# Two bits per round in the choice of tokens, inside the experts' block, and the scatter-add in three parts

## The chip, the core and the metric

The kernel runs on one core of a Trainium2 chip. The metric is the device time of one launch in microseconds (us). PE is TensorE, PEld its weight load, DVE is VectorE, ACT ScalarE, POOL GpSimd and SP SyncE; an engine's name with a q (SPq) is its DMA queue or its sequencer.

## What is computed

The reference is one layer of a bidirectional encoder over 2064 tokens of width 1024: layer norm, a mixer (windowed attention beside a Fourier branch), layer norm, a mixture of 16 experts, layer norm. The change lies in the mixture, where each expert chooses its 258 best tokens:

```python
def expert_choice_moe(h, w_router, w_gate, w_up, w_down):
    cap = CAPACITY_FACTOR * L // N_EXPERTS            # 258
    aff = jax.nn.softmax(jnp.einsum('bld,de->ble', h, w_router), axis=-1)
    g, idx = lax.top_k(jnp.swapaxes(aff, 1, 2), cap)
    xg = h[bidx, idx]
    a = jnp.einsum('becd,edf->becf', xg, w_gate)
    b = jnp.einsum('becd,edf->becf', xg, w_up)
    y = jnp.einsum('becf,efd->becd', jax.nn.silu(a) * b, w_down)
    y = y * g[..., None]
    return jnp.zeros_like(h).at[bidx, idx].add(y)
```

## The kernel before, in words

The program is a row of blocks that run one after the other, with a barrier of all engines between them: input projection, attention and Fourier, merge (which ends with the router's softmax in `kept["affinity"]`, 17 tiles of tokens by 16 experts), `choose_tokens`, `experts` and `last_norm`.

`choose_tokens` finds, for all 16 experts at once, the threshold that the 258th best affinity sets. Affinities are positive floats, so their bits order as integers do, and the threshold is found bit by bit from the top: 30 rounds in a hardware loop (L1751). In a round DVE sets a bit in a trial (L1753), compares all 272 values of a partition with it (L1755), PE counts over partitions with 17 matmuls against ones (L1715), and DVE keeps the bit where the count is at least 258 (L1759, L1762). Then the tokens above the threshold, and as many equal ones as there is room for, are ranked by matmuls against a triangular matrix (L1720, L1722), which gives each chosen token its slot (`place`, L1786), and DVE splits the affinity into three bf16 parts beside the token number (`fields`, L1788 to L1798). Three small tables are loaded first; DVE waits for them (L1746).

`experts` then runs the 16 experts. Expert `e` has 3 rounds of gate and up and 2 rounds of down, each of two pairs, so 6 steps of gate and up (some 12 us each on PE) and 4 of down. SP loads weights into four slots of a staging buffer (L1914); a slot is loaded anew when ACT has rounded it to its high part (`w_hi`, L2035) and DVE has made the low part (`w_lo`, L2092). Three matmuls (L100 to L102) stand for one product in high precision. ACT's order is written out by hand: `w_hi` of the next pair, then the activation of the features that PE finished, or in the down steps the high part of the next expert's tokens (`x_hi`, L2061) and the copy of outputs (L2056). The first gate matmul of an expert waits for the last `x_lo` (L1973).

The output of expert `e - 1` is turned by PE and scaled by DVE (L2170) in the 6 gate and up steps of expert `e`, a sixth in each. POOL gathers the token rows of expert `e + 1` with three indirect DMAs of 86 rows (L2232) after step 1, and adds the 258 output rows to `total` in memory with three indirect DMAs that accumulate (L2244), after step 5. A small addition (`tick`, L2221) takes the semaphores before each group of DMAs. After the last expert the block ends when all of its scatter-adds have landed (L2258), and `last_norm` loads `total`.

Of the kernel before, what the change touches and what calls it, by code (L numbers as in the profile page):

```python
# [7 lines left out]
F32 = mybir.dt.float32  # L8
F32R = mybir.dt.float32r
BF16 = mybir.dt.bfloat16  # L10
# [1647 lines left out]
BITS = 30  # L1658
FIELDS = 5


def choose_tokens(nc, kept, dram):

    with ExitStack() as stack:
        m = Memory(nc, stack, "top")
        T, E = N_TILES, N_EXPERTS
        by_expert = [P, T, E]
        ones = m.sbuf("ones", [P, P], BF16)  # L1670
        before_in = m.sbuf("before_in", [P, P])
        before = m.sbuf("before", [P, P], BF16)
        ids = m.sbuf("ids", [P, T, 2])
        slots_in = m.sbuf("slots_in", [P, CAP])
        found = m.sbuf("found", [P, E], I32)
        trial = m.sbuf("trial", [P, E], I32)
        bit = m.sbuf("bit", [P, E], I32)
        bit_value = m.sbuf("bit_value", [P, E])
        extra = m.sbuf("extra", [P, E], I32)
        mask = m.sbuf("mask", by_expert, BF16)  # L1680
        above = m.sbuf("above", by_expert, BF16)
        equal = m.sbuf("equal", by_expert, BF16)
        chosen = m.sbuf("chosen", by_expert, BF16)
        rank = m.sbuf("rank", by_expert)
        room = m.sbuf("room", [P, E])
        rest = m.sbuf("rest", by_expert)
        ps_count = m.psum("count_sum", [P, E])
        ps_before = m.psum("before_sum", by_expert)

        loaded = m.sem("loaded")  # L1690
        const_set = m.sem("const_set")
        step = m.sem("step")
        mask_ready = m.sem("mask_ready")
        counted = m.sem("counted")
        sums_done = m.sem("sums_done")
        affinity = kept["affinity"][:].rearrange("p (t e) -> p t e", e=E)
        place, fields = kept["place"], kept["fields"]

        def over_tiles(x):

            return x.unsqueeze(1).to_broadcast(by_expert)

        with nc.Block() as block:
            @block.sync
            def _(sp):
                sp.dma_start(before_in[:], dram["before"]).then_inc(loaded, 16)
                sp.dma_start(ids[:], dram["token_ids"].rearrange("p (t a) -> p t a", a=2)).then_inc(loaded, 16)
                sp.dma_start(slots_in[:], dram["slot_numbers"]).then_inc(loaded, 16)

            @block.tensor  # L1710
            def _(pe):
                def count(of):

                    for t in range(T):
                        last = pe.matmul(ps_count[:], ones[:], of[:, t, :], start=(t == 0), stop=(t == T - 1))  # L1715
                    return last

                def rank_among(of):

                    pe.matmul(ps_before[:], before[:], of[:], start=True, stop=False)  # L1720
                    for t in range(T - 1):
                        last = pe.matmul(ps_before[:, t + 1:, :], ones[:],  # L1722
                                         of[:, t, :].unsqueeze(1).to_broadcast([P, T - 1 - t, E]),
                                         start=False, stop=(t == T - 2))
                    return last

                with pe.Fori(0, BITS) as i:

                    pe.wait_ge(mask_ready, i + 1)
                    count(mask).then_inc(counted, 1)  # L1730

                pe.wait_ge(mask_ready, BITS + 1)
                count(above)
                rank_among(equal).then_inc(sums_done, 1)

                pe.wait_ge(mask_ready, BITS + 2)
                rank_among(chosen).then_inc(sums_done, 1)

            @block.vector
            def _(dve):  # L1740
                dve.memset(ones[:], 1.0)
                dve.memset(found[:], 0)
                dve.memset(bit[:], 1 << (BITS - 1))
                dve.memset(bit_value[:], float(1 << (BITS - 1))).then_inc(step, 1)
                dve.wait_ge(step, 1)
                dve.wait_ge(loaded, 48)  # L1746
                dve.tensor_copy(before[:], before_in[:])
                dve.tensor_copy(kept["slot_numbers"][:], slots_in[:]).then_inc(step, 1)
                dve.wait_ge(step, 2)
                STEPS = 5  # L1750
                with dve.Fori(0, BITS) as i:  # L1751
                    done = STEPS * i + 2
                    dve.tensor_tensor(trial[:], found[:], bit[:], ALU.bitwise_or).then_inc(step, 1)  # L1753
                    dve.wait_ge(step, done + 1)
                    dve.tensor_tensor(mask[:], affinity, over_tiles(trial[:].bitcast(F32)), ALU.is_ge).then_inc(mask_ready, 1)  # L1755
                    dve.tensor_scalar(bit[:], bit[:], 1, None, ALU.logical_shift_right).then_inc(step, 1)

                    dve.wait_ge(counted, i + 1)
                    dve.scalar_tensor_tensor(out=extra[:], in0=ps_count[:], scalar=CAP - 0.5, in1=bit_value[:],  # L1759
                                             op0=ALU.is_gt, op1=ALU.mult).then_inc(step, 1)  # L1760
                    dve.wait_ge(step, done + 3)
                    dve.tensor_tensor(found[:], found[:], extra[:], ALU.bitwise_or).then_inc(step, 1)  # L1762
                    dve.tensor_scalar(bit_value[:], bit_value[:], 0.5, None, ALU.mult).then_inc(step, 1)
                    dve.wait_ge(step, done + 5)
                at = STEPS * BITS + 2
                threshold = over_tiles(found[:].bitcast(F32))
                dve.tensor_tensor(above[:], affinity, threshold, ALU.is_gt)
                dve.tensor_tensor(equal[:], affinity, threshold, ALU.is_equal).then_inc(mask_ready, 1)

                dve.wait_ge(sums_done, 1)  # L1770
                dve.tensor_scalar(room[:], ps_count[:], -1.0, float(CAP), ALU.mult, ALU.add).then_inc(step, 1)
                at += 1
                dve.wait_ge(step, at)

                dve.tensor_tensor(rest[:], ps_before[:], over_tiles(room[:]), ALU.is_lt).then_inc(step, 1)
                dve.wait_ge(step, at + 1)
                dve.tensor_tensor(rest[:], rest[:], equal[:], ALU.mult).then_inc(step, 1)
                dve.wait_ge(step, at + 2)
                dve.tensor_tensor(chosen[:], rest[:], above[:], ALU.add).then_inc(mask_ready, 1)
                dve.wait_ge(sums_done, 2)  # L1780
                at += 2
                dve.tensor_scalar(rank[:], ps_before[:], 1.0, None, ALU.add).then_inc(step, 1)
                dve.wait_ge(step, at + 1)
                dve.tensor_tensor(rank[:], rank[:], chosen[:], ALU.mult).then_inc(step, 1)
                dve.wait_ge(step, at + 2)
                dve.tensor_scalar(place[:], rank[:], -1.0, None, ALU.add)  # L1786
                for part in range(2):
                    dve.tensor_copy(fields[:, :, :, part], ids[:, :, part].unsqueeze(2).to_broadcast(by_expert))  # L1788

                dve.tensor_copy(fields[:, :, :, 2], affinity).then_inc(step, 1)  # L1790
                dve.wait_ge(step, at + 3)
                dve.tensor_tensor(rest[:], affinity, fields[:, :, :, 2], ALU.subtract).then_inc(step, 1)
                dve.wait_ge(step, at + 4)
                dve.tensor_copy(fields[:, :, :, 3], rest[:]).then_inc(step, 1)
                dve.wait_ge(step, at + 5)
                dve.tensor_tensor(rest[:], rest[:], fields[:, :, :, 3], ALU.subtract).then_inc(step, 1)
                dve.wait_ge(step, at + 6)
                dve.tensor_copy(fields[:, :, :, 4], rest[:]).then_inc(step, 1)  # L1798
                dve.wait_ge(step, at + 7)
# [9 lines left out]
HALF_F = F_TILES // 2  # L1809


def experts(nc, kept, dram):

    with ExitStack() as stack:
        m = Memory(nc, stack, "moe")
# [56 lines left out]
        scattered = m.sem("scattered")  # L1872
        CARRY = 5

        def is_down(q):
# [633 lines left out]
```

## Time and profile before

| | us |
|---|---|
| median of 3 runs (3665.8, 3668.1, 3682.59) | 3668.1 |
| the profiled execution, whole | 3676.51 |
| the profiled execution, span of its instructions | 3674.8 |
| PE busy in the span | 3201.3 (87%) |
| DVE busy | 1729.2 (47%) |
| ACT busy | 1378.6 (38%) |
| POOL busy | 716.1 (19%) |

The span is 1.7 us shorter than the time of the same execution, which is 8.4 us above the median of the three. Busy shares are means over stages. The choice of tokens begins at 1571 us in the span and the experts' block at 1658 us; the last matmul of the experts ends near 3569 us. The rest behind it is the last scatter-add and the last norm. A wait in the rows below stands in square brackets in a timeline row: how long the engine was idle ahead of the instruction, and what released it.

### The profile page before, as it was taken

How to read it: one execution, taken by the hardware profiler on the slowest of the kernel's cores; microseconds unless marked ns; L12 is line 12 of the kernel's file. 1: busy time of each engine (PE TensorE's matmuls, PEld its weight loads, DVE VectorE, ACT ScalarE, POOL GpSimd, SP SyncE). 2: the span in 40 equal slices, each digit the busy share in tenths (PEclk: the TensorE clock that was granted, in tenths of full speed). 3: DMA queues.
4: the chain of work that ended last, by engine and by line, in shares of the span. 5: the costliest groups of instructions: out<-in, count | busy, mean ns of one | idle time of the engine just before them, and what ended most of it. 6: DMA issues, size and time to landing. Idle time of an engine off the chain costs nothing. (4 is left out here: it accounts for less than half of the span.)

```text
span 3674.8 us, 63600 instructions
## 1 busy us (share of the span) xinstructions
PE 3201.3 (87%) x24739; PEld 3116.3 (85%) x24739; DVE 1729.2 (47%) x3353; ACT 1378.6 (38%) x2323; POOL 716.1 (19%) x470
## 2 busy tenths in 40 slices
PE   6999999687857999936999999999999999999980
PEld 5899999577756888826999999999999999999970
DVE  6100000466654556545555555555555555554436
ACT  6211111366653443203443444443444344443422
POOL 1555100133312222201011010110101010110016
PEclk9999999899889999957999999999999999999995
DMA  3343221455543333206565666556565666656635
GB/s 110 122 135 129 86 69 63 124 117 120 113 125 116 120 126 117 88 14 169 180 196 160 184 184 186 170 174 196 175 194 155 184 179 176 180 175 188 189 89 201
DMA packets 491124, 530.53 MB, mean 144 GB/s; under 512 B 77137, under 2 KB 454881, under 8 KB 486929
## 3 DMA queue, kind: packets, MB, share of 16 engines
q1 hardware_dynamic: 407264, 432.49, 38.7%
q0 software_dynamic: 81328, 86.25, 9.2%
q10 hardware_dynamic: 2304, 8.39, 0.6%
q8 instruction: 188, 3.08, 0.4%
q14 instruction: 40, 0.32, 0.0%
HBM read 440.06 MB, written 86.66 MB: 143 GB/s over the span
## 5 line engine op out<-in xcount | busy, mean ns | idle before, releaser
L100 PE MATMUL moe_sums<-moe_x_hi,moe_w_lo 128*128 128x258 f32 x3072 | 893.6, 291 | 53.2 <-DVE moe_x_lo L2108 40.3
L101 PE MATMUL moe_sums<-moe_x_lo,moe_w_hi 128*128 128x258 f32 x3072 | 881.6, 287 | 0.0
L102 PE MATMUL moe_sums<-moe_x_hi,moe_w_hi 128*128 128x258 f32 x3072 | 881.3, 287 | 0.0
L2092 DVE TENSOR_TENSOR moe_w_lo<-moe_stage,moe_w_hi 128x2048 fp32r<-128x2048 f32 (+1 forms) x320 | 653.2, 2075 | 368.1 <-ACT moe_w_hi L2035 361.1
L100 PEld LDWEIGHTS moe_sums<-moe_x_hi,moe_w_lo 128*128 128x128 f32 x3072 | 595.8, 194 | 56.1 <-issue 53.7
L2035 ACT ACTIVATE moe_w_hi<-moe_stage 128x2048 fp32r<-128x2048 f32 (+1 forms) x320 | 543.3, 1733 | 171.5 <-DMA moe_stage<-in_w_e_gate 71.8
L101 PEld LDWEIGHTS moe_sums<-moe_x_lo,moe_w_hi 128*128 128x128 f32 x3072 | 598.6, 195 | 0.0
L102 PEld LDWEIGHTS moe_sums<-moe_x_hi,moe_w_hi 128*128 128x128 f32 x3072 | 594.0, 193 | 0.0
L100 PE MATMUL moe_sums<-moe_h_hi,moe_w_lo 128*128 128x258 f32 x1536 | 443.8, 289 | 16.6 <-DVE moe_w_lo L2092 15.5
L102 PE MATMUL moe_sums<-moe_h_hi,moe_w_hi 128*128 128x258 f32 x1536 | 434.5, 283 | 0.0
L101 PE MATMUL moe_sums<-moe_h_lo,moe_w_hi 128*128 128x258 f32 x1536 | 433.8, 282 | 0.0
L100 PE MATMUL inp_proj<-inp_h_hi,inp_w_lo 128*128 128x344 f32 x1248 | 404.0, 324 | 16.5 <-DVE inp_h_lo L357 13.6
L101 PE MATMUL inp_proj<-inp_h_lo,inp_w_hi 128*128 128x344 f32 x1248 | 403.6, 323 | 0.0
L102 PE MATMUL inp_proj<-inp_h_hi,inp_w_hi 128*128 128x344 f32 x1248 | 402.1, 322 | 0.0
L2221 POOL TENSOR_TENSOR moe_tick_pool<-moe_tick_pool 1x1 f32<-1x1 f32 x32 | 5.9, 183 | 1640.5 <-DVE moe_gain_part L2137 920.2
L100 PEld LDWEIGHTS moe_sums<-moe_h_hi,moe_w_lo 128*128 128x128 f32 x1536 | 291.2, 190 | 18.9 <-ACT moe_y_t L2056 16.8
L2045 ACT ACTIVATE moe_hidden<-moe_sums 128x258 f32<-128x258 f32 x192 | 74.4, 388 | 592.1 <-PE moe_sums L102 592.1
L101 PEld LDWEIGHTS moe_sums<-moe_h_lo,moe_w_hi 128*128 128x128 f32 x1536 | 293.3, 191 | 0.0
L102 PEld LDWEIGHTS moe_sums<-moe_h_hi,moe_w_hi 128*128 128x128 f32 x1536 | 291.9, 190 | 0.0
L2099 DVE TENSOR_TENSOR moe_hidden<-moe_hidden,moe_sums 128x258 f32<-128x258 f32 x192 | 80.9, 421 | 417.4 <-ACT moe_hidden L2045 417.4
L363 DVE TENSOR_TENSOR inp_w_lo<-inp_w_stage,inp_w_hi 128x1024 fp32r<-128x1024 f32 x26 | 35.5, 1365 | 483.5 <-ACT inp_w_hi L291 483.5
L100 PEld LDWEIGHTS inp_proj<-inp_h_hi,inp_w_lo 128*128 128x128 f32 x1248 | 238.2, 191 | 18.4 <-DVE inp_h_lo L357 13.7
(220 smaller groups left out, 5684.8 us busy)
## 6 DMA issues: line engine op xcount, KB each, us to landing
moe_stage<-in_w_e_gate SPq DMA_DIRECT2D x96, 1024.0 KB, 7.4
moe_stage<-in_w_e_up SPq DMA_DIRECT2D x96, 1024.0 KB, 7.8
moe_stage<-in_w_e_down SPq DMA_DIRECT2D x128, 768.0 KB, 5.2
u_t<-inp_u_out SPq DMA_DIRECT2D x26, 1032.0 KB, 5.0
mrg_gate<-u_t SPq DMA_DIRECT2D x56, 256.0 KB, 3.1
inp_w_stage<-in_w_in SPq DMA_DIRECT2D x26, 512.0 KB, 6.1
mid_early_fold<-in_seq_dft POOLq DMA_DIRECT2D x24, 350.4 KB, 7.6
inp_x_in<-in_x SPq DMA_DIRECT2D x16, 512.0 KB, 3.6
```

The lines of the kernel that those rows point to most:

```text
L100: pe.matmul(out, w_lo, x_hi, start=first, stop=False)
L101: pe.matmul(out, w_hi, x_lo, start=False, stop=False)
L102: return pe.matmul(out, w_hi, x_hi, start=False, stop=last)
L363: dve.tensor_tensor(w_lo[:, slot], w_stage[:, slot], w_hi[:, slot].bitcast(F32), ALU.subtract).then_inc(w_lo_made, 1)
L2035: act.activation(w_hi[:, s, :width(q)], stage[:, s, :width(q)], ACT.Copy).then_inc(w_hi_made, 1)
L2045: act.activation(hidden[:, j], sums[:, 2 * j, :CAP], ACT.Silu).then_inc(silu_done, 1)
L2092: dve.tensor_tensor(w_lo[:, s, :w], stage[:, s, :w], w_hi[:, s, :w].bitcast(F32), ALU.subtract).then_inc(w_lo_made, 1)
L2099: dve.tensor_tensor(hidden[:, j], hidden[:, j], sums[:, 2 * j + 1, :CAP], ALU.mult).then_inc(product_done, 1)
L2221: pool.tensor_tensor(ticks["pool"][:, 0:1], ticks["pool"][:, 1:2], ticks["pool"][:, 1:2], ALU.add).then_inc(ticked, 1)
```

## The change

`choose_tokens` and its block go; its work moves into the experts' block. A round tries three values for two bits at once, so 15 rounds, written out one by one, stand in the place of 30 in a loop: the comparison has 816 values a partition, a matmul 48 columns, and a maximum over the three trials (L2146 of the changed kernel) is new. `fields` are made by POOL, from the affinities and the token numbers alone. SP issues the four weight loads of the first expert's first round ahead of the three small tables, which DVE waits for after round 0, and POOL ahead of `fields`. POOL's scatter-add is issued in three parts, after steps 1, 3 and 5, each with its own tick. The diff, cut to that:

```diff
 def load(e, q, first):
...
-                for q in range(ROUNDS):
-                    load(0, q, first=(q == 0))
+                load(0, 0, first=True)
+                sp.dma_start(before_in[:], dram["before"]).then_inc(choice_loaded, 16)
+                sp.dma_start(ids[:], dram["token_ids"].rearrange("p (t a) -> p t a", a=2)).then_inc(choice_loaded, 16)
+                sp.dma_start(slots_in[:], dram["slot_numbers"]).then_inc(choice_loaded, 16)
+                for q in range(1, ROUNDS):
+                    load(0, q, first=False)
...
+                for step in range(SEARCH_STEPS):
+                    pe.wait_ge(mask_ready, step + 1)
+                    for t in range(T):
+                        last = pe.matmul(ps_count[:], ones[:], mask[:, :, t, :], start=(t == 0), stop=(t == T - 1))
+                    last.then_inc(counted, 1)
...
+                def search_step(step):
+
+                    dve.tensor_tensor(trial[:], found[:].unsqueeze(1).to_broadcast([P, TRIALS, E]), bits[:],
+                                      ALU.bitwise_or).then_inc(trial_ready, 1)
+                    dve.wait_ge(trial_ready, step + 1)
+                    dve.tensor_tensor(mask[:], all_affinity.unsqueeze(1).to_broadcast(by_trial),
+                                      trial[:].bitcast(F32).unsqueeze(2).to_broadcast(by_trial), ALU.is_ge
+                                      ).then_inc(mask_ready, 1)
+                    dve.tensor_scalar(bits[:], bits[:], STEP_BITS, None, ALU.logical_shift_right).then_inc(choice_set, 1)
+
+                    dve.wait_ge(counted, step + 1)
+                    dve.scalar_tensor_tensor(out=passed[:], in0=ps_count[:], scalar=CAP - 0.5, in1=bit_values[:],
+                                             op0=ALU.is_gt, op1=ALU.mult).then_inc(passed_ready, 1)
+                    dve.wait_ge(passed_ready, step + 1)
+                    dve.reduce_max(extra[:], passed[:].rearrange("p c e -> p e c"), AX.X).then_inc(extra_ready, 1)
+                    dve.tensor_scalar(bit_values[:], bit_values[:], 2.0 ** -STEP_BITS, None, ALU.mult).then_inc(choice_set, 1)
+                    dve.wait_ge(extra_ready, step + 1)
+                    dve.tensor_tensor(found[:], found[:], extra[:], ALU.bitwise_or).then_inc(found_ready, 1)
+                    dve.wait_ge(found_ready, step + 1)
...
+                for step in range(SEARCH_STEPS):
+                    search_step(step)
+                    if step == 0:
+                        dve.wait_ge(choice_loaded, 48)
+                        dve.tensor_copy(before[:], before_in[:])
+                        dve.tensor_copy(kept["slot_numbers"][:], slots_in[:])
+                rank_tokens()
+
                 dve.memset(ticks["dve"][:], 0.0).then_inc(product_done, 2)
+                dve.wait_ge(fields_step, 7)
                 columns(0)
...
-                def scatter(e, n):
-                    pool.wait_ge(y_scaled, 2 * S * (e + 1))
+                def scatter(e, s, n):
+
+                    pool.wait_ge(y_scaled, 2 * S * e + 2 * s + 2)
                     pool.wait_ge(token_out_set, e + 1)
-                    if not (isinstance(e, int) and e == 0):
+                    if s == 0 and not (isinstance(e, int) and e == 0):
 
                         pool.wait_ge(scattered, 16 * S * e)
                     tick(n)
-                    for s in range(S):
-                        pool.indirect_dma_start(dram["total"], bass.IndirectOffsetOnAxis(ap=token_out[:, s:s + 1], axis=0),
-                                                y_rows[:, s, :], None, compute_op=ALU.add).then_inc(scattered, 16)
+                    pool.indirect_dma_start(dram["total"], bass.IndirectOffsetOnAxis(ap=token_out[:, s:s + 1], axis=0),
+                                            y_rows[:, s, :], None, compute_op=ALU.add).then_inc(scattered, 16)
 
                 def body(e, earlier, following):
+                    n = 4 * e - 2 if earlier else 1
                     if following:
-                        gather(e + 1, 2 * e if earlier else 1)
+                        gather(e + 1, n)
+                        n = n + 1
                     if earlier:
-                        scatter(e - 1, 2 * e + 1 if following else 2 * e)
-
+                        for s in range(S):
+                            scatter(e - 1, s, n + s)
+
+                def token_fields():
+
+                    pool.wait_ge(choice_loaded, 48)
+                    for part in range(2):
+                        pool.tensor_copy(all_fields[:, :, :, part], ids[:, :, part].unsqueeze(2).to_broadcast(by_expert)
+                                         ).then_inc(fields_step, 1)
...
```

Two places show how the order of the instructions moves. The first is SP's queue where the choice of tokens begins, of the kernel before (`top_` names are tiles of `choose_tokens`, `moe_` names of `experts`):

```order
L1706 DMA top_before_in<-in_before 128x128
L1707 DMA top_ids<-in_token_ids 128x34
L1708 DMA top_slots_in<-in_slot_numbers 128x258
L1703 UNCONDITIONAL_BRANCH
L1896 UNCONDITIONAL_BRANCH
L1914 DMA moe_stage<-in_w_e_gate 128x8x256
L1914 DMA moe_stage<-in_w_e_up 128x8x256
L1914 DMA moe_stage<-in_w_e_gate 128x8x256
```

And the same place of the changed kernel, with no barrier between the tables and the weights:

```order
L1820 DMA moe_stage<-in_w_e_gate 128x8x256
L1820 DMA moe_stage<-in_w_e_up 128x8x256
L1820 DMA moe_stage<-in_w_e_gate 128x8x256
L1820 DMA moe_stage<-in_w_e_up 128x8x256
L1824 DMA moe_before_in<-in_before 128x128
L1825 DMA moe_ids<-in_token_ids 128x34
L1826 DMA moe_slots_in<-in_slot_numbers 128x258
L1820 DMA moe_stage<-in_w_e_gate 128x8x256
```

The three tables now stand behind four weight loads on SP's queue.

The second place is the body of POOL's loop over the experts (gather, then scatter-add of the expert before), of the kernel before:

```order
L2221 TENSOR_TENSOR moe_tick_pool<-moe_tick_pool 1x1
L2232 DMA moe_x_rows<-h,moe_token_next 86x1024 x3
L2237 REGISTER_ALU
L2241 ISA
L2220 REGISTER_ALU
L2221 TENSOR_TENSOR moe_tick_pool<-moe_tick_pool 1x1
L2244 DMA total<-moe_y_rows,moe_token_out 2064x1024 x3
```

And of the changed kernel:

```order
L2223 DMA moe_x_rows<-h,moe_token_next 86x1024 x3
L2229 ISA
L2233 REGISTER_ALU
L2211 REGISTER_ALU
L2212 TENSOR_TENSOR moe_tick_pool<-moe_tick_pool 1x1
L2235 DMA total<-moe_y_rows,moe_token_out 2064x1024
L2229 REGISTER_ALU
L2212 TENSOR_TENSOR moe_tick_pool<-moe_tick_pool 1x1
L2235 DMA total<-moe_y_rows,moe_token_out 2064x1024
```

The three scatter-adds, which stood in one row behind one tick, have a tick and waits of their own each (the third follows in the same way).

## Rows read from the trace of the kernel before

**Rows 1.** Windows between gathers: busy PE, PEld, DVE, ACT, POOL; clock, DMA share, GB/s.

```profile
1723.20:1832.16 108.96, 108.96 (x951) 108.96 (x951) 59.24 (x84) 48.38 (x62) 5.68 (x4) 1.00 0.62 184
1832.16:1949.94 117.78, 113.06 (x965) 112.69 (x964) 61.98 (x88) 47.85 (x61) 14.98 (x8) 0.97 0.60 180
3247.49:3366.69 119.20, 112.86 (x964) 112.50 (x963) 62.08 (x88) 47.78 (x61) 15.04 (x9) 0.97 0.60 178
```

**Rows 2.** PE's waits, experts 1 to 13 (1880 to 3400): us, times, longest.

```profile
PE moe_sums L100 <- DVE moe_x_lo L2108: 38.4, 10, 5.8
PE moe_sums L100 <- issue: 12.8, 3, 4.8
PE moe_sums L100 <- DVE moe_w_lo L2092: 11.8, 9, 2.1
```

**Rows 3.** Timeline of ACT, expert 2: start, duration, instruction, idle before.

```profile
1998.02 2.85 ACT L2035 ACTIVATE moe_w_hi<-moe_stage 128x1536 fp32r<-128x1536 f32 x2
...
2022.93 1.49 ACT L2035 ACTIVATE moe_w_hi<-moe_stage 128x1536 fp32r<-128x1536 f32 x1 [5.71 <-DMA moe_stage<-in_w_e_down]
...
2030.63 1.92 ACT L2035 ACTIVATE moe_w_hi<-moe_stage 128x2048 fp32r<-128x2048 f32 x1 [5.11 <-DMA moe_stage<-in_w_e_gate]
```

**Rows 4.** The timeline of SP, two pairs of weight loads of expert 2.

```profile
1978.43 2.65 SPq L1914 DMA_DIRECT2D moe_stage<-in_w_e_down  x2
...
2001.42 2.12 SPq L1914 DMA_DIRECT2D moe_stage<-in_w_e_down  x2
```

**Rows 5.** The windows view behind the last matmul, where only scatter-adds move data.

```profile
3574.00:3576.00 2.00, 0.00 (x0) 0.00 (x0) 0.00 (x0) 0.00 (x0) 1.70 (x2) 0.50 0.14 19
3580.00:3582.00 2.00, 0.00 (x0) 0.00 (x0) 0.00 (x0) 0.00 (x0) 0.00 (x0) 0.50 0.43 70
```

**Rows 6.** Timeline of one round of the search, and ranking matmuls behind it.

```profile
1577.93 0.18 DVE L1753 TENSOR_TENSOR top_trial<-top_found,top_bit 128x16 int32<-128x16 int32 x1 [0.51 <-DVE top_bit_value L1763]
1578.14 0.44 DVE L1755 TENSOR_TENSOR top_mask<-kept_affinity,top_trial 128x272 bf16<-128x272 f32 x1
...
1578.64 0.62 PE L1715 MATMUL top_count_sum<-top_mask,top_ones 128*128 128x16 bf16 x17 [1.73 <-DVE top_mask L1755]
...
1580.26 0.17 DVE L1753 TENSOR_TENSOR top_trial<-top_found,top_bit 128x16 int32<-128x16 int32 x1 [0.49 <-DVE top_bit_value L1763]
...
1646.24 2.02 PE L1722 MATMUL top_before_sum<-top_equal,top_ones 128*128 128x256 bf16 x16
```

**Rows 7.** The timeline of DVE ahead of the search.

```profile
1574.95 0.23 DVE L1747 CAST top_before<-top_before_in 128x128 bf16<-128x128 f32 x1 [3.39 <-DMA top_slots_in<-in_slot_numbers]
```

**Rows 8.** The timeline of ACT at the first weights.

```profile
1666.16 1.91 ACT L2035 ACTIVATE moe_w_hi<-moe_stage 128x2048 fp32r<-128x2048 f32 x1 [1.12 <-DMA moe_stage<-in_w_e_up]
```

**Rows 9.** The timeline of POOL and DVE at the end of the merge.

```profile
1559.79 2.34 POOL L1637 TENSOR_TENSOR mrg_rows<-mrg_rows,mrg_ln 128x1024 f32<-128x1024 f32 x1
...
1560.42 1.74 DVE L1588 TENSOR_SCALAR kept_affinity<-mrg_soft_exp,mrg_soft 128x16 f32<-128x16 f32 x1
```

**Rows 10.** Timeline of DVE from the search into the experts' block.

```profile
1644.74 0.44 DVE L1767 TENSOR_TENSOR top_above<-kept_affinity,top_found 128x272 bf16<-128x272 f32 x1 [0.21 <-DVE top_bit_value L1763]
...
1653.18 0.30 DVE L1786 TENSOR_SCALAR kept_place<-top_rank 128x272 f32<-128x272 f32 x1
...
1658.14 0.18 DVE L2116 COPY moe_place<-kept_place 128x17 f32<-128x17 f32 x1
```

**Rows 11.** The first gather: PE's wait for it, and all gathers' landing.

```profile
1687.92 1.12 PE L1950 MATMUL moe_turned<-kept_ident,moe_x_rows 86*128 86x86 f32 x6 [22.06 <-DMA moe_x_rows<-h,moe_token_next]
...
DMA to landing us min/median/max: 8.6/11.8/20.0
```

**Rows 12.** The timeline behind the last matmul of the experts.

```profile
3564.31 1.08 PE L1966 MATMUL moe_turned<-kept_ident,moe_y_t 128*86 128x128 f32 x8 [0.48 <-ACT moe_y_t L2056]
3564.99 4.49 DVE L2170 TENSOR_SCALAR moe_y_rows<-moe_turned,moe_gain_now 86x512 f32<-86x512 f32 x6 [7.85 <-PE moe_turned L1966]
...
3569.57 0.18 POOL L2221 TENSOR_TENSOR moe_tick_pool<-moe_tick_pool 1x1 f32<-1x1 f32 x1 [30.38 <-DVE moe_y_rows L2170]
```

More of the change, by code:

```diff
@@ L1658 @@
 BITS = 30
+STEP_BITS = 2
+TRIALS = 2 ** STEP_BITS - 1
+SEARCH_STEPS = BITS // STEP_BITS
 FIELDS = 5
[L1662 to L1799, printed above, removed]
@@ L1809, with choose_and_run_experts @@
 HALF_F = F_TILES // 2
-def experts(nc, kept, dram):
+def choose_and_run_experts(nc, kept, dram):
     with ExitStack() as stack:
@@ L1841, in experts @@
         gain_now = m.sbuf("gain_now", [R, S])
+        T, E = N_TILES, N_EXPERTS
+        by_expert = [P, T, E]
+        by_trial = [P, TRIALS, T, E]
+        ones = m.sbuf("ones", [P, P], BF16)
+        before_in = m.sbuf("before_in", [P, P])
+        before = m.sbuf("before", [P, P], BF16)
+        ids = m.sbuf("ids", [P, T, 2])
+        slots_in = m.sbuf("slots_in", [P, CAP])
+        found = m.sbuf("found", [P, E], I32)
+        bits = m.sbuf("bits", [P, TRIALS, E], I32)
+        bit_values = m.sbuf("bit_values", [P, TRIALS, E])
+        trial = m.sbuf("trial", [P, TRIALS, E], I32)
+        passed = m.sbuf("passed", [P, TRIALS, E])
+        extra = m.sbuf("extra", [P, E], I32)
+        mask = m.sbuf("mask", by_trial, BF16)
+        above = m.sbuf("above", by_expert, BF16)
+        equal = m.sbuf("equal", by_expert, BF16)
+        chosen = m.sbuf("chosen", by_expert, BF16)
+        rank = m.sbuf("rank", by_expert)
+        room = m.sbuf("room", [P, E])
+        rest = m.sbuf("rest", by_expert)
+        gain_rest = m.sbuf("gain_rest", by_expert)
         sums = m.psum("sums", [P, 4, BANK])
@@ L1844, in experts @@
         picked = m.psum("picked", [R, S, FIELDS])
+        choice = m.psum("choice", [P, BANK])
+        ps_count = choice[:, :TRIALS * E].rearrange("p (c e) -> p c e", e=E)
+        ps_above = choice[:, :E]
+        ps_before = choice[:, P:P + T * E].rearrange("p (t e) -> p t e", e=E)
+        all_affinity = kept["affinity"][:].rearrange("p (t e) -> p t e", e=E)
+        all_places, all_fields = kept["place"], kept["fields"]
         ticks = {name: m.sbuf(f"tick_{name}", [1, 2]) for name in ("act", "dve", "pool")}
@@ L2018, in body, with rank_among @@
                         down(e, step // 2, step % 2, following)
+                def rank_among(of):
+                    pe.matmul(ps_before[:], before[:], of[:], start=True, stop=False)
+                    for t in range(T - 1):
+                        last = pe.matmul(ps_before[:, t + 1:, :], ones[:],
+                                         of[:, t, :].unsqueeze(1).to_broadcast([P, T - 1 - t, E]),
+                                         start=False, stop=(t == T - 2))
+                    return last
+                for step in range(SEARCH_STEPS):
[3 more added lines that the diff above has]
+                    last.then_inc(counted, 1)
+                pe.wait_ge(mask_ready, SEARCH_STEPS + 1)
+                for t in range(T):
+                    pe.matmul(ps_above[:], ones[:], above[:, t, :], start=(t == 0), stop=(t == T - 1))
+                rank_among(equal).then_inc(ranked, 1)
+                pe.wait_ge(mask_ready, SEARCH_STEPS + 2)
+                rank_among(chosen).then_inc(ranked, 1)
                 pick(0)
@@ new lines, in rank_tokens @@
+                def rank_tokens():
+                    threshold = over_tiles(found[:].bitcast(F32))
+                    dve.tensor_tensor(above[:], all_affinity, threshold, ALU.is_gt)
+                    dve.tensor_tensor(equal[:], all_affinity, threshold, ALU.is_equal).then_inc(mask_ready, 1)
+                    dve.wait_ge(ranked, 1)
+                    dve.tensor_scalar(room[:], ps_above, -1.0, float(CAP), ALU.mult, ALU.add).then_inc(rank_step, 1)
+                    dve.wait_ge(rank_step, 1)
+                    dve.tensor_tensor(rest[:], ps_before, over_tiles(room[:]), ALU.is_lt).then_inc(rank_step, 1)
+                    dve.wait_ge(rank_step, 2)
+                    dve.tensor_tensor(rest[:], rest[:], equal[:], ALU.mult).then_inc(rank_step, 1)
+                    dve.wait_ge(rank_step, 3)
+                    dve.tensor_tensor(chosen[:], rest[:], above[:], ALU.add).then_inc(mask_ready, 1)
+                    dve.wait_ge(ranked, 2)
+                    dve.tensor_scalar(rank[:], ps_before, 1.0, None, ALU.add).then_inc(rank_step, 1)
+                    dve.wait_ge(rank_step, 4)
+                    dve.tensor_tensor(rank[:], rank[:], chosen[:], ALU.mult).then_inc(rank_step, 1)
+                    dve.wait_ge(rank_step, 5)
+                    dve.tensor_scalar(all_places[:], rank[:], -1.0, None, ALU.add).then_inc(rank_step, 1)
+                    dve.wait_ge(rank_step, 6)
@@ new lines, in _ @@
+                dve.memset(ones[:], 1.0).then_inc(choice_set, 1)
+                for c in range(TRIALS):
+                    dve.memset(bits[:, c, :], (c + 1) << (BITS - STEP_BITS)).then_inc(choice_set, 1)
+                    dve.memset(bit_values[:, c, :], float((c + 1) << (BITS - STEP_BITS))).then_inc(choice_set, 1)
+                dve.memset(found[:], 0).then_inc(choice_set, 1)
+                dve.wait_ge(choice_set, 2 * TRIALS + 2)
+                for step in range(SEARCH_STEPS):
[4 more added lines that the diff above has]
+                        dve.tensor_copy(kept["slot_numbers"][:], slots_in[:])
@@ L2253, in _ @@
+                token_fields()
                 pool.memset(ticks["pool"][:], 0.0).then_inc(tick_set, 1)
@@ L2256, in _ @@
                 each_expert(pool, body)
-                scatter(N_EXPERTS - 1, 2 * N_EXPERTS - 1)
+                for s in range(S):
+                    scatter(N_EXPERTS - 1, s, 4 * N_EXPERTS - 3 + s)
                 pool.wait_ge(scattered, 16 * S * N_EXPERTS)
@@ L2444, in trunk @@
         kept["slot_numbers"] = m.sbuf("slot_numbers", [P, CAP], F16)
-        choose_tokens(nc, kept, dram)
-        experts(nc, kept, dram)
+        choose_and_run_experts(nc, kept, dram)
     last_norm(nc, dram, out)
```

23 lines of the change are left out of this document (added).

## The prediction

> **What bounds the kernel now.** I read the windows view by experts first, then PE's waits, then ACT's timeline in one expert, and last the timeline where the tokens are chosen. PE sets the pace of the experts. Between the gathers of experts 1 and 2, a stretch in which nothing is scattered, it never idles, its granted clock is 1.00 and a period takes 108.96 us [rows 1]. From the next period on, each holds one scatter-add: from 1832.16 to 3366.69 there are 13 periods, 118.0 us each, with PE idle for about 5 us and a mean granted clock of 0.97 [rows 1]. The first of these periods differs in work by four turns of outputs, each 4 transposes, half of the 1.08 us that 8 take [rows 12]; so a period without a scatter would take 108.96 + 4 × 0.54 = 111.1 us, and 6.9 us per period go with it.
>
> Where they go is shown in two steps. PE waits, in 13 experts, 38.4 + 12.8 us for the last token parts before an expert's first matmul (those put down to "issue" stand at the same place) and 11.8 us for low weights in the down steps [rows 2]: 3.9 and 0.9 us per expert. The remaining 6.9 - 4.8 = 2.1 us is the clock: PE resumes at its lower level, 1.2 GHz. Both waits start on ACT, whose `w_hi` waits 5.71 us for a down load and then 5.11 us for a gate load [rows 3]; the token parts stand behind them on ACT's queue. The down load was issued as the second of the pair that SP sent from 2001.42 to 2003.5 [rows 4], so it took some 19 us, while three scatter-adds ran.
>
> Why: one scatter-add alone keeps a share of 0.14 of the 16 DMA engines busy, about 2 of them, at 19 GB/s; three keep 0.43 busy [rows 5]. So 86 rows of 4 KB (0.35 MB) take some 15 to 18 us on two engines (19, or a third of 70 GB/s), and a weight load, cut over all 16, lands when its pieces on those two have passed between rows. The Trainium skill (DMA: Bandwidth & Descriptors, "Why a DMA increments its semaphore by 16 and not by 1") says that a DMA uses the largest number of engines up to 16 that divides its rows, here 2 for 86; the 0.14 agrees.
>
> The choice of tokens is a serial chain, with PE and DVE in turn: a round takes 2.33 us [rows 6], 30 of them some 69 us, and nothing else runs.
>
> **The change, part by part.**
>
> *Search.* From a trial to its mask 0.21 us passes, from mask to matmul 0.50, from matmul to the next trial 1.62 [rows 6]. The mask grows from 272 to 816 values. A 16-value operation takes 0.18, the 272-value mask 0.44, so 1.02 ns per value and +0.56 us (at most +0.88, were it all per value). The 17 matmuls go from 16 to 48 columns: the ranking's 16 matmuls, 2176 columns in sum, took 2.02 us [rows 6], 0.93 ns per column, so 17 × 48 take 0.76 against 0.62, +0.14; at most they triple, +1.24. The trial and the compare of counts grow by 32 values each, +0.06. The maximum is a new small operation with its wait, +0.24 (0.2 to 0.4); beside it now stands the halving of bit values, -0.17. The written-out rounds save the loop's end: ahead of the next trial DVE was idle 0.49 us, ahead of the code behind the loop 0.21 [rows 6, 10], -0.28. A round is 2.33 + 0.56 + 0.14 + 0.06 + 0.24 - 0.17 - 0.28 = 2.88 us; bounds 2.4 and 4.5.
>
> *Start of the search.* Before, DVE waited 3.39 us for the tables [rows 7]. Now they queue behind 4 MB of weights. In the experts' block these start at 1658.1, and the second of the four was in use at 1666.16 [rows 8], with 1.91 + 1.12 us, hence about 3 us, per load; so the fourth lands 14 us after the block's start, and the tables after 15 (12 to 18). The block starts at 1571; round 0 ends by 1575, and DVE waits until 1586. With 0.5 us of copies and 14 × 2.88, the search ends at 1626.8. It ended at 1644.74 [rows 10]: 17.9 us sooner. POOL waits for the tables too, then makes `fields` in seven operations of some 0.7 us (272 values, from 2.34 us for 1024 [rows 9] plus strided output) during rounds 1 to 3. A small DVE operation beside a POOL one took 1.74 us and ended with it [rows 9]; I take 2 us off, between 0 and 5. The Trainium skill (SBUF — State Buffer, "Who interferes with whom") makes this stricter: a VectorE instruction with two SBUF inputs is locked out for the whole of a GpSimd one that reads SBUF. Trial, mask and `found` are of that kind; by the rule the 5 would be nearer than the 2. So the search gives 15.9 us.
>
> *Fields and block switch.* From `place` to the first column of expert 0, 4.96 us pass [rows 10]; without `fields` and the barrier some 0.5 remain: 4.5. Their cover on POOL is some 40 us of search; without it their 4.5 us would come back.
>
> *First gather.* PE waited 22 us for it [rows 11], while up to six weight loads shared the DMA engines. Four of these are now long done; two still come, issued when `w_lo` is made. The slowest gather landed in 20.0 us, the median in 11.8 [rows 11]: a gain of 0 to 8, I take 3. ACT's first `w_hi` moves under the search, and waited for nothing that PE needed: 0.
>
> *Tail.* DVE scaled six outputs in 4.49 us from 3564.99, and POOL's tick came at 3569.57 [rows 12]. The first part can now go after two outputs, 3566.5, 3.1 us sooner; two more ticks with their issue cost 0.3 each: 2.5 (0 to 3).
>
> *Experts.* The same three DMAs and no byte less, but the parts go after steps 1, 3 and 5. POOL's queue delays nothing: the gather stands first and is released in step 1 as well. Part 3 starts when all three started, so on its engines the down load lands as late as now and the 0.9 us wait for low weights stays. But the second and third DMA, which now hold four more engines for some us longer, are gone. Then the gate load comes 3 us behind the down load, near 2026 in the place of 2030.63 [rows 3]; ACT is 4.6 us further there, more than the 3.9 that PE waits for token parts. So 3.9 + 2.1 = 6.0 us per expert go. What is late next is a load beside part 2: the pair issued at 1978.43 stands to part 2 as that of 2001.42 to part 3, 23.0 us sooner [rows 4]. Its second load then lands at 2022.9 - 23.0 = 1999.9 and is wanted at 1998.02 + 1.43 = 1999.45 [rows 3]; I take off this 0.5. Over 14 experts (1 to 14) that is 14 × 5.5 = 77 us, with ends of 0 and 14 × 6.9 = 97.
>
> *Sum.* 15.9 + 4.5 + 3 + 2.5 + 77 = 103 us. The profiled execution, 3676.5, becomes 3573.5. It lies 8.4 us above the median of the three; from the median, 3668.1, I get **3565 us**. Its own bounds (search ±8, gather ±4, experts 45 to 90) give 3545 to 3600.
>
> **The rivals.** The first three change the size, the last the sign.
>
> *The whole stall goes* (0.15): part 3 alone lets the down load land in time. For it: less traffic. Against it: the load's late pieces lie on engines that part 3 uses just as before. 26 + 97: 3545 us.
>
> *The experts gain little* (0.16): the backlog behind part 3 is what held the gate load too, or parts 1 and 2 give a stall back. For it: ACT waits 5.71 us first for the down load, and this wait may alone suffice. 26 us remain, 3642; with half of it, 3615.
>
> *The search does not get shorter* (0.08): round near its upper bound of 4.5, or POOL's locks and the late tables together. The 15.9 turn to about 0: 3581.
>
> *New stalls* (0.04), the other side: each part alone holds two engines as long as the three together held six, 16 us, so there are three slow stretches per expert and not one. The Trainium skill (same page as first, "Queues, rings and completion order") has each engine serve its queues in turn, which says the same: a load is slow whenever one engine is shared, however few are. It decides from the point where a load beside part 1 or 2 lands over 3 us after ACT wants it. Then each new stall costs what the waits of one expert cost now, 4.8 us: 2 × 4.8 × 14 - 26 = +108, 3776 us. Against it: in the gate and up steps a load has 18 to 20 us until use [rows 3, 4], in the down steps, beside part 3, some 14.
>
> **How the numbers follow.** The forecast has 0.57. From no change a measurement of this kernel can tell about 0.5%, 18 us. The range, 3535 to 3625, takes in the forecast, the whole stall, the long search and the nearer third of "little": about 0.83. Faster by over 0.5% are all cases but new stalls and those of "little" in which the front gives under 18: 0.90; within 0.5%: 0.06; slower: 0.04.
>
> **What would show it.** Right: 15 rounds of about 2.9 us; DVE waiting some 11 us for the tables after round 0; POOL's `fields` inside the search; periods of 112 to 113 us; PE's waits for token parts nearly gone, ACT's gate wait under 1.5 us, its down wait still near 5 us; clock at 1.00 between experts. Wrong: periods still near 118, with as many waits for token parts; new ACT waits at the pair wanted at 1998; rounds over 3.4 us.

## The result, and the profile after

The changed kernel takes 3647.1 us (median of 7, 3640.1 to 3657.2) beside 3675.1 for the kernel before on the same chip (median of 7; the three runs that the forecast started from had 3668.1): a ratio of 0.9924, interval 0.9906 to 0.9941, so 28 us or 0.8% faster where 103 were forecast. The profiled spans, 3674.8 and 3644.3 us, differ by 30.5. The gather that opens the 13 loop periods comes 18.3 us sooner, the periods save 6.8, the last period 2.2, the tail behind its matmuls 2.9 (32.1 to 29.2) and the last norm 0.4. (The gather before that one comes 19.8 us sooner; 1.5 are lost again in the first period, at a clock of 0.98.) So nearly the whole miss is the experts' term, 7 + 2 us in the place of 77.

First the windows between gathers (busy PE, PEld, DVE, ACT, POOL; clock, DMA share, GB/s), as [rows 1]: the first period, the second, and the 13 with a scatter-add together.

```profile
1703.45:1813.88 110.43, 110.43 (x951) 110.43 (x951) 59.26 (x84) 48.40 (x62) 5.68 (x4) 0.98 0.60 182
1813.88:1930.15 116.27, 112.27 (x965) 111.90 (x964) 62.00 (x88) 47.94 (x61) 15.57 (x11) 0.99 0.61 182
1813.88:3341.64 1527.76, 1468.22 (x12521) 1463.48 (x12520) 806.33 (x1132) 622.25 (x781) 200.51 (x131) 0.98 0.61 180
```

1527.76 / 13 = 117.52 us a period; before it was 118.04. PE's waits in the experts (us, times, longest) answer to [rows 2], ACT's two rows in expert 2 to [rows 3]:

```profile
PE moe_sums L100 <- issue: 42.5, 13, 4.4
PE moe_sums L100 <- DVE moe_w_lo L2024: 16.3, 11, 3.0
```

```profile
2001.74 1.49 ACT L1967 ACTIVATE moe_w_hi<-moe_stage 128x1536 fp32r<-128x1536 f32 x1 [4.34 <-DMA moe_stage<-in_w_e_down]
...
2005.70 1.92 ACT L1967 ACTIVATE moe_w_hi<-moe_stage 128x2048 fp32r<-128x2048 f32 x1 [0.60 <-DMA moe_stage<-in_w_e_gate]
```

The transfers went as forecast. ACT still waits 4.34 us for the down load, but the gate load's wait fell from 5.11 to 0.60 us (in 1880 to 3400 all gate waits fell from 62.1 to 8.3 us, while the down waits went from 57.5 to 65.9), and no wait of PE for token parts is left. Yet PE idles at the same place, now with "issue" as the reason, at 13 boundaries of 13. The timeline of one of them, DVE and then PE:

```profile
2012.85 0.75 DVE L2040 TENSOR_TENSOR moe_x_lo<-moe_turned,moe_x_hi 128x258 fp32r<-128x258 f32 x2
```

```profile
2014.32 0.28 PE L102 MATMUL moe_sums<-moe_h_hi,moe_w_hi 128*128 128x258 f32 x1
2017.59 0.58 PE L100 MATMUL moe_sums<-moe_x_hi,moe_w_lo 128*128 128x258 f32 x1 [2.99 <-issue]
2017.96 0.42 PE L101 MATMUL moe_sums<-moe_x_lo,moe_w_hi 128*128 128x258 f32 x1
```

Its granted clock, in windows before and behind that place (columns as above):

```profile
2013.00:2014.00 1.00, 1.00 (x11) 1.00 (x10) 0.96 (x6) 0.00 (x0) 0.00 (x0) 1.00 1.10 376
2017.60:2019.60 2.00, 2.00 (x9) 2.00 (x10) 2.00 (x2) 1.25 (x1) 0.00 (x0) 0.50 0.25 75
```

The last token part is done at 2013.6, before the last down matmul ends at 2014.6, and the next matmul starts 3 us later, at 1.2 GHz (0.50, a matmul 0.42 us long where 0.28 is usual). In the kernel before the late token part ended the same stretch, 3.02 us long, and took the blame:

```profile
2037.71 0.75 DVE L2108 TENSOR_TENSOR moe_x_lo<-moe_turned,moe_x_hi 128x258 fp32r<-128x258 f32 x2
...
2038.80 0.58 PE L100 MATMUL moe_sums<-moe_x_hi,moe_w_lo 128*128 128x258 f32 x1 [3.02 <-DVE moe_x_lo L2108]
```

The boundaries into expert 1 and into expert 15 show no such wait. They are the two at which PE's hardware loop does not jump back: expert 0 stands written out ahead of it, and behind its last pass the code runs on.

The choice of tokens, DVE's and PE's timelines (answering to [rows 6, 7, 10, 11]):

```profile
1587.01 0.95 DVE L2186 CAST moe_before<-moe_before_in 128x128 bf16<-128x128 f32 x1 [12.85 <-DMA moe_slots_in<-in_slot_numbers]
...
1592.80 1.42 DVE L2137 TENSOR_TENSOR moe_mask<-kept_affinity,moe_trial 128x816 bf16<-128x816 f32 x1
...
1595.87 0.21 DVE L2134 TENSOR_TENSOR moe_trial<-moe_found,moe_bits 128x48 int32<-128x48 int32 x1
...
1598.77 0.21 DVE L2134 TENSOR_TENSOR moe_trial<-moe_found,moe_bits 128x48 int32<-128x48 int32 x1
...
1630.67 0.44 DVE L2156 TENSOR_TENSOR moe_above<-kept_affinity,moe_found 128x272 bf16<-128x272 f32 x1
...
1639.55 0.18 DVE L2048 COPY moe_place<-kept_place 128x17 f32<-128x17 f32 x1
```

```profile
1669.05 1.12 PE L1860 MATMUL moe_turned<-kept_ident,moe_x_rows 86*128 86x86 f32 x6 [21.48 <-DMA moe_x_rows<-h,moe_token_next]
```

A round takes 2.90 us, the wait for the tables 12.85. Two rounds beside POOL's `fields` (1586.95 to 1593.7) take 3.96 and 3.89 us, with masks of 1.52 and 1.42 us where 1.01 is usual.

### The profile page after: what moved, and what is told of

It reads as the page before. It is cut to its first block and busy times, and to the rows that moved or that the text cites. A ratio compares the mean times of both kernels' runs of the same rounds, so it can differ in the third digit from the quotient of the medians.

```text
span 3644.3 us, 62826 instructions
## 1 busy us (share of the span) xinstructions
PE 3196.8 (88%) x24484; PEld 3111.4 (85%) x24484; DVE 1723.7 (47%) x3275; ACT 1379.2 (38%) x2323; POOL 733.1 (20%) x509
## 5 line engine op out<-in xcount | busy, mean ns | idle before, releaser
L2212 POOL TENSOR_TENSOR moe_tick_pool<-moe_tick_pool 1x1 f32<-1x1 f32 x64 | 13.6, 212 | 1670.9 <-DVE moe_gain_part L2071 933.9
```

The costliest lines, as they stand in the source:

```text
L2212: pool.tensor_tensor(ticks["pool"][:, 0:1], ticks["pool"][:, 1:2], ticks["pool"][:, 1:2], ALU.add).then_inc(ticked, 1)
```

## The experiments

**Theory:** PE's jump back costs 3 us of idle time and the clock behind it in each pass, and in the kernel before it lay under the late token parts; so taking either away alone shows little. **Rivals:** the scatter-add holds PE in another way, or an operand at the boundary is late. The first edit writes PE's loop out, in the changed kernel (e1), in the kernel before (e2), and with the scatter-add in one piece (e4):

```diff
-        def each_expert(eng, body, alone=1):
+        def each_expert(eng, body, alone=1, written_out=False):
...
-            with eng.Fori(1, N_EXPERTS - alone) as e:
-                body(e, True, True)
-            for e in range(N_EXPERTS - alone, N_EXPERTS):
+            if not written_out:
...
+            else:
+                alone_from = 1
+            for e in range(alone_from, N_EXPERTS):
                 body(e, True, e + 1 < N_EXPERTS)
...
-                each_expert(pe, body)
+                each_expert(pe, body, written_out=True)
```

> The changed kernel with PE's loop over experts written out, so that PE's stream has no jump back; all else as it was. Theory (the jump): the 3.0 to 3.3 us that PE idles, put down to issue, at each of 13 boundaries, and the half clock behind them, come from the jump back of PE's loop. Then the issue waits vanish, the granted clock between experts is 0.99 to 1.00, a period falls from 117.5 to 112 or 113 us, and the kernel to about 3580 (3570 to 3595) from 3647. Rival (the scatter): the idle time comes from the scatter-add that still runs; then periods stay near 117.5 and the time within 10 us of 3647. Second rival (a late operand at the boundary, hidden in the issue wait): the same idle appears as a wait for x_lo, w_lo or y_t, again near 3647.

> The kernel before with PE's loop over experts written out, the scatter-add in one piece as it was. Theory (two causes that overlap): the late token parts hold the first matmul of an expert by about as much as the jump does, so taking the jump away alone leaves waits for x_lo of 2 to 4 us per expert; the time falls by 0 to 30 us from 3675, much less than in the changed kernel. Rival (the jump alone, the late token parts are its consequence): the x_lo waits go with the jump, and the time falls by 60 us or more, to 3615 or under. At the boundary behind the last pass of the loop, where there is no jump back, the wait for x_lo was only 1.0 us, which speaks for the rival.

> The changed kernel with PE's loop written out and the scatter-add back in one piece after step 5. Theory (two causes that overlap): without the jump the one-piece scatter is what holds PE, waits for x_lo of 2 to 4 us per expert come back, and the time is 25 to 60 us above that of the changed kernel with the loop written out. Rival (the scatter in parts never mattered): the two are within 10 us of each other, apart from some 2.5 us at the tail.

Two more split the change without touching the loop: the parts alone in the kernel before (e7), and the new choice of tokens alone (e8, the reverse edit in the changed kernel):

```diff
-                        scatter(e - 1, 2 * e + 1 if following else 2 * e)
+                        for s in range(S):
+                            scatter(e - 1, s, n + s)
```

> The kernel before with the scatter-add in three parts alone; search, blocks and loops as before. Theory (the jump covers it): periods fall only from 118.0 to about 117.5 and the tail by 2.5 to 3 us, so the time falls by 5 to 14 us, a ratio of 0.996 to 0.9985. Rival (the prediction's term for the experts, 77 us plus 2.5 at the tail): a ratio of 0.978.

> The changed kernel with the scatter-add back in one piece after step 5, so the new choice of tokens alone. Theory: nearly all of the 28 us that the change won come from the choice of tokens (18.9 us to the first tokens by the traces), so the time is 7 to 12 us above the changed kernel's, a ratio to the kernel before of 0.994 to 0.996. Rival (the parts won the 28 us and the search little): a ratio of 0.998 or more.

| choice of tokens | scatter-add | PE's loop | ratio to before | us per period |
|---|---|---|---|---|
| old | one piece | loop | 1 | 118.04 |
| old (e7) | three parts | loop | 0.9956 [0.9938, 0.9973] | 118.08 |
| old (e2) | one piece | written out | 0.9965 [0.9950, 0.9979] | 116.79 |
| new (e8) | one piece | loop | 0.9959 [0.9943, 0.9975] | 117.57 |
| new (the change) | three parts | loop | 0.9924 [0.9906, 0.9941] | 117.52 |
| new (e4) | one piece | written out | 0.9904 [0.9874, 0.9934] | 117.31 |
| new (e1) | three parts | written out | 0.9696 [0.9666, 0.9727] | 112.05 |

(A period is the time between the gathers that open and close the 13 loop periods, over 13.) With the new choice of tokens, the parts alone give 0.35%, the written-out loop alone 0.55%, both together 2.6%: 97 us by the ratios, where one edit alone finds 13 and the other 20. e1, at 3568.9 us, came out 11 us below its figure and 1 below its range, and e4, at 3643.9, lies 75 us above it, 15 more than the range. e7 gained a little more than expected, 16 us, though the periods of its profiled run did not fall; that run, 3670.5 us, is the slowest of its six, 8.5 above their median, so its periods cannot say where the 16 us went. e2 and e8 came out as expected. PE's waits in e1, then in e2:

```profile
PE moe_sums L100 <- DVE moe_w_lo L2028: 10.9, 11, 1.9
```

```profile
PE moe_sums L100 <- DVE moe_x_lo L2112: 42.8, 13, 4.6
PE moe_sums L100 <- DVE moe_w_lo L2096: 9.2, 9, 2.4
```

The busy time of the 13 periods of e1 stands in its window:

```profile
1812.91:3269.62 1456.71, 1445.69 (x12520) 1443.15 (x12519) 805.08 (x1131) 622.72 (x781) 200.43 (x130) 1.00 0.63 189
```

In e1 nothing is left but the low weights, which the forecast had kept. In e2 the jump is gone and the token parts are late, by 3.3 us on average over 13 boundaries (two of them under 1 us, the longest 4.6).

**Does the idle time need the scatter-add?** e3 leaves it out:

```diff
-                    pool.indirect_dma_start(dram["total"], bass.IndirectOffsetOnAxis(ap=token_out[:, s:s + 1], axis=0),
-                                            y_rows[:, s, :], None, compute_op=ALU.add).then_inc(scattered, 16)
```

> The changed kernel with all 48 scatter-add DMAs and the waits for them left out (the outputs of the experts are never added to total); ticks and all other work stay. Theory (the jump): PE's 13 issue waits of 3.0 to 3.3 us stay; only the waits for w_lo (16.3 us in 13 experts) and the last scatter's landing go; periods of 116 to 117 us, the time 3610 to 3635. Rival (the prediction's reading: 6.9 us per period go with the scatter): periods of 111 to 112 us, no issue waits, the time near 3560.

The time was 3581.7 us, ratio 0.9731 [0.9697, 0.9765], between the two and outside both. The waits decide:

```profile
PE moe_sums L100 <- issue: 39.2, 13, 3.2
```

All 13 stay, 3.0 us each, and periods take 115.2 us, 4.1 above the 111.1 of the forecast and 0.8 under my own range. So the reading that 6.9 us per period go with the scatter-add is wrong. Most of the time that was missing from my own sum lies behind the last matmul: the tail falls from 29.2 to 5.2 us, as nothing waits for a last scatter-add to land, a term that I had not put a number to.

**One cost per jump?** e5 puts two experts into each pass, so 6 jumps are left.

```diff
+                with pe.Fori(0, (N_EXPERTS - 2) // 2) as i:
+                    body(2 * i + 1, True, True)
+                    body(2 * i + 2, True, True)
```

> The changed kernel with two experts in each pass of PE's loop, so 7 passes with 6 jumps back in the place of 14 with 13. Theory (the jump): 6 issue waits of some 3.1 us are left, and 7 of 13 times the 5.5 us by which a period of the changed kernel exceeds one of the written-out loop (117.5 against 112.05) go: 38 us, to about 3609 (3600 to 3620). Rival (what costs is the length of PE's stream or something that comes with each expert whatever the loop): 3640 or more, or the waits double in length with the doubled body.

It took 3604.0 us, ratio 0.9804 [0.9783, 0.9825]. PE's issue waits from 1860 to 3300:

```profile
PE moe_sums L100 <- issue: 15.6, 5, 3.4
```

3.1 us each, five of the six jumps (at the sixth, 4.87 us of idle time stand under `w_lo`), and the 13 periods shrink by 36 us for 7 jumps, 5.2 each.

**Any jump, or one over a long body?** e9 and its control e10 leave out the scatter-add and turn the last four outputs behind the last gate and up step; both run the same 963 matmuls per expert (12520 in 13 periods). In e9 two of the three gate and up rounds are one inner loop, so the body holds 771.

```diff
+                        with pe.Fori(1, UP_ROUNDS) as i:
+                            gate_and_up(e, i, 0)
+                            gate_and_up(e, i, 1)
```

> Without the scatter-add, the four last turns of outputs moved behind the last gate and up step (on PE and DVE), and on PE the second and third round of gate and up written once in an inner loop of two passes. PE's body in the program is so 771 matmuls with as many weight loads in the place of 963, while as many run; there is one jump more per expert, a short one over 192 matmuls. Theory A (the jump back is far: the body is longer than what the chip holds of PE's instructions, and 771 are short enough): no issue waits, neither at the expert's boundary nor at the inner jump, periods of 111 to 112 us. Theory B (every far jump back costs, however long the body): 13 issue waits of some 3 us stay, none at the short inner jump, periods near 115. Rival (every jump costs): 26 issue waits, periods of 118 to 119. The input projection's loop of 288 matmuls with its 11 jumps and no issue wait speaks against the last.

> The control for the short body: the same without the scatter-add and with the four last turns moved, but the three rounds written out in PE's loop (963 matmuls in the body). Both theories: 13 issue waits of 3.0 to 3.2 us, 39 us in all, and periods of 115 to 116 us, as without the scatter-add alone (115.2).

e9 took 3556.8 us, e10 3618.4 (ratios 0.9679 [0.9645, 0.9712] and 0.9845 [0.9809, 0.9880]). PE's waits in the loop periods, then the window of the 13 periods, first of e9 and then of e10:

```profile
PE moe_turned L1876 <- DVE moe_y_rows L2110: 21.2, 13, 1.6
```

```profile
1813.97:3278.43 1464.46, 1443.00 (x12520) 1436.25 (x12519) 803.63 (x1131) 620.91 (x781) 132.34 (x91) 1.00 0.57 177
```

```profile
PE moe_sums L100 <- issue: 39.6, 13, 3.2
PE moe_turned L1876 <- DVE moe_y_rows L2105: 21.2, 13, 1.6
```

```profile
1814.85:3336.60 1521.75, 1460.70 (x12520) 1451.52 (x12519) 804.73 (x1131) 620.80 (x781) 132.33 (x92) 0.99 0.56 172
```

Theory A holds: with a jump more per expert there is no issue wait at all, and 57.3 us go in 13 periods (39.6 idle, the rest clock, 0.99 to 1.00). The periods, 112.65 and 117.06 us, are both longer than expected, as the moved turns brought waits for outputs, 1.6 us per expert in both. The DMA view has a queue for the instructions themselves (packets, MB, share of 16 engines). Over the 13 periods of the changed kernel, of e1 and of e9:

```profile
q8 instruction: 130, 2.13, 0.6%
```

```profile
q8 instruction: 99, 1.62, 0.5%
```

```profile
q8 instruction: 4, 0.07, 0.0%
```

With the long body ten packets of 16 KB come in each pass (130 in e10 too); with the short one PE's stream is fetched hardly at all. e1 fetches as well, 7.6 packets an expert, and PE waits for none of them. So it is not fetching that costs, but the fetch behind a jump back.

The Trainium skill (Runtime: NRT & Kernel Launch, "Instruction fetch mechanics") says that PE holds 2048 instructions, filled in blocks of 256 in the order of the program, and that a taken branch to a target outside the current window of two blocks stalls until it is fetched. The trace agrees that such a jump stalls, but not with a window of two blocks: 771 matmuls and 771 weight loads, 1542 instructions, loop without a stall, and the measurement decides. How long is too long stays open. The long body has 963 matmuls and 963 weight loads, 1926 instructions besides all waits, and by that section's 256 a block the 99 packets of e1 come to an estimate of 1950 an expert. So the limit lies between 1542 and the length of the long body; whether it is 2048 no run here shows.

**The rest.** e6 issues the tables first, with PE's loop written out; e11 writes all five engines' loops out as well; e12 also holds two weight loads back until the first gather has landed.

```diff
+                sp.dma_start(before_in[:], dram["before"]).then_inc(choice_loaded, 16)
...
                 load(0, 0, first=True)
-                sp.dma_start(before_in[:], dram["before"]).then_inc(choice_loaded, 16)
...
-            with eng.Fori(1, N_EXPERTS - alone) as e:
+            for e in range(1, N_EXPERTS):
...
+                        if isinstance(e, int) and e == 0 and q == 1 and s == 0:
+                            sp.wait_ge(gathered, 16 * S)
```

> The changed kernel with PE's loop written out and the three small tables issued ahead of the four weight loads. Theory: DVE's wait for the tables after round 0, 12.85 us, shrinks to under 2 us, the first gather's wait stays at 21 to 22 us because the weights have long landed by then anyway, and the time falls by 9 to 13 us from that of the written-out loop alone (3569), to 3556 to 3560. Rival (the weights queue behind the tables and the first products wait for them, or POOL's work beside the rounds costs more where it starts earlier): 3565 or more.

> The small tables first and the loops over experts of all five engines written out, not of PE alone. Theory: only PE's jump is on the path, since the others have idle time at the boundary; so the time is within 8 us of that with PE's loop alone written out (3552, a ratio of 0.967). Rival (jumps of ACT, DVE or SP delay operands as well, for instance the low weights that PE still waits for): 3540 or less, a ratio of 0.963 or less.

> PE's loop written out, the small tables first, and the first two weight loads of the second round, which SP issues just behind the first gather, wait until the first gather has landed. Theory: these two loads, and not the four of the first round, are what the first gather shared the DMA engines with before and after the change alike (PE's wait 22.06 and 21.48 us); without them PE's wait falls to 9 to 13 us and the time by 8 to 12 us, to 3541 to 3545, a ratio of 0.964. Rival (86 rows of 4 KB take that long by themselves): the wait stays at 20 us or more, the time at 3552.

They took 3552.4, 3559.0 and 3556.0 us, ratios 0.9670 [0.9652, 0.9688], 0.9679 [0.9644, 0.9715] and 0.9667 [0.9649, 0.9685]. DVE's wait in e6 and PE's in e12:

```profile
1569.48 0.95 DVE L2190 CAST moe_before<-moe_before_in 128x128 bf16<-128x128 f32 x1 [0.42 <-DMA moe_slots_in<-in_slot_numbers]
```

```profile
1649.52 1.12 PE L1866 MATMUL moe_turned<-kept_ident,moe_x_rows 86*128 86x86 f32 x6 [18.23 <-DMA moe_x_rows<-h,moe_token_next]
```

The tables' 12.85 us shrink to 0.42, and by the ratios e6 gains 10 us on e1. e6 and e12, equal by their ratios, are the fastest forms that do the whole work, 3.3% under the kernel before. The other engines' jumps show no cost clear of the noise. In e12 the first gather's wait fell only to 18.23 us, not to 9 to 13, and the kernel gained nothing on e6: the gather is long by itself, and the rival holds for all but 3.3 us of the wait.

## Why the prediction was wrong

- **Experts, wrong.** The step that failed is "a period without a scatter would take 111.1 us, and 6.9 us per period go with it". The figure was right: e1 less its 0.84 us of low-weight waits is 111.2, e9 less its waits for outputs 111.0. What it was put down to was not. The period taken as clean differed from the others in two things: it has no scatter-add, and PE does not jump back behind it. The step "those put down to issue stand at the same place" folded three waits of another cause into the token parts' account [rows 2]. The trace of before already showed it: at these three boundaries the last token part was done 1.4 to 2.4 us before PE started, where 0.3 to 0.8 us stand between the two in the other ten. Either cause alone keeps a period at 116.8 (e2, no jump) or 115.2 (e3, no scatter-add), and the change, with the jump and the parts, at 117.5. With the jump away, the parts win 75 us (e4 to e1, by the medians, tail included), where 77 + 2.5 were forecast: the mechanism of the transfers was right, the gate wait that goes and the down wait that stays included, but PE had a second thing to wait for. One row under that mechanism agreed by luck: the 0.14 taken for one scatter-add [rows 5] is the mean of 0.04 and 0.23 in its two microseconds, with the second already issued at 3572.72; what bears out two engines each is the 0.43 of three, 6.9 of 16.
- **Rivals.** The nearest in time was "the experts gain little" at 3642, but by neither of its mechanisms: the gate load does come early, and parts 1 and 2 give no stall back (PE's only wait in e1 is the low weights', 10.9 us in 13 periods).
- **Search, right to 2 us.** Round 2.90 (forecast 2.88), tables 12.85 (11), POOL's cover 2.05 in two rounds (2). By the lock rule of the Trainium skill (SBUF — State Buffer, "Who interferes with whom") it would have been nearer 5; the masks, 1.01 us by themselves, were stretched to 1.52 and 1.42. The end of the search came 14.1 us sooner, not 15.9.
- **Fields and block switch, right:** from the threshold to `columns` 8.88 us, was 13.40: 4.5.
- **First gather, mis-sized:** 0.6 in the place of 3. Its wait, 21.48, was 22.06 [rows 11]; e12 shows why.
- **Tail, right:** 2.9 against 2.5.

## What to carry to other kernels

A stretch that two late things end together shows only the later one in a wait row; before pricing its removal, ask what is released next and when. A clean stretch proves a cause only if it differs from the others in nothing else: look at loop entries and exits. On PE, compare a loop body's matmuls and weight loads with what its instruction queue fetches per pass; a shorter body, or none, may be worth more than the transfers around it.

## What the runs showed of the hardware

The far jump back of PE cost 3.0 to 3.3 us of idle time on average (2.9 to 3.2 each time without the scatter-add in e3 and e10, 2.6 to 4.4 with it in the changed kernel) and 1.4 to 1.7 us of clock each time (17.7 us more of PE's busy time in e10 than in e9, 22.5 more in the changed kernel than in e1, over 13). A body with fewer instructions, though it ran one more jump per expert, took 62 us off the same work. Fetching PE's stream in a straight line, 7.6 packets of 16 KB an expert in e1, cost no wait. The three gather DMAs of 86 rows took 16.7 us from the first issue to use in e12, with no weight load beside them.
